# Output stage of a gated delta-rule layer: strip sums, early gating and interleaved spreading of the norm factor

## What was changed

Five things are altered. The sums of the two token halves go to rows 0 to 63 and 64 to 127 of one PSUM bank, not to two banks at rows 0 to 7; the root and the inverse then work on 128 partitions by 260 columns, not on 8 by 520. The sums of all heads are signalled at once at the end, and the squares go to the 8 heads of a dead buffer, not to 3 slots. Norm weight and gate are multiplied into each head in one operation into another dead buffer, four heads of them ahead of the root, and after the spread one multiplication is left. The spread of a head contracts over 64 rows for each token half, with a matrix (`pick`) made in this stage; two heads are spread ahead of the projection, and the other six between the heads of the first two projected tiles. ScalarE runs a one-column Sqrt at the start, and the weight splits stand at other places in the programs of ScalarE and VectorE.

```diff
--- before.py
+++ after.py
@@ -1653,21 +1653,26 @@
 def gdn_out(nc, d, o, g, v):
 
 
+
+
     with ExitStack() as ctx:
         sc = Scope(nc, ctx, "gdno")
         ps = sc.ps("ps", [P, 8, 512])
         w = Weights(sc, KT * P, 3, 3)
         y_hi, y_lo = [sc.sb(n, [P, KT, N], F32R) for n in ("y_hi", "y_lo")]
         proj = OutProjection(sc, g, ps, w, 0, y_hi, y_lo)
-        sq = sc.sb("sq", [P, 3, N])
-        to_row = sc.sb("to_row", [P, GH, GH])
-        rows = sc.sb("rows", [P, N])
+        sq, gated = v.q, v.k
+        to_row = sc.sb("to_row", [P, GH, 64])
+        row_of = sc.sb("row_of", [P, 64])
+        pick = sc.sb("pick", [P, GH, P])
+        rows = sc.sb("rows", [P, H])
         made = sc.sem("made")
         squared = sc.sem("squared")
         summed = sc.sem("summed")
         rooted = sc.sem("rooted")
         inverted = sc.sem("inverted")
         spread = sc.sem("spread")
+        gate_done = sc.sem("gate_done")
         scaled = sc.sem("scaled")
         dve_own = sc.sem("dve_own")
         block = ctx.enter_context(nc.Block())
@@ -1678,36 +1683,42 @@
 
         @block.tensor
         def _(pe):
-            pe.wait_ge(made, 2)
+            pe.wait_ge(made, 1)
             for h in range(GH):
                 pe.wait_ge(squared, h + 1)
                 for u in range(2):
-                    mm = pe.matmul(ps[0:GH, u, 0:H], to_row[:, h, :], sq[:, h % 3, u * H:(u + 1) * H],
+                    mm = pe.matmul(ps[64 * u:64 * u + 64, 0, 0:H], to_row[:, h, :], sq[:, h, u * H:(u + 1) * H],
                                    start=(h == 0), stop=(h == GH - 1))
-                mm.then_inc(summed, 1)
-            pe.wait_ge(inverted, 1)
-            for h in range(GH):
-                if h >= 3:
-                    pe.wait_ge(scaled, h - 2)
+            mm.then_inc(summed, 1)
+
+            def spread_root(h):
+
+                pe.wait_ge(inverted, 1)
+                if h >= 2:
+                    pe.wait_ge(scaled, h - 1)
                 for u in range(2):
-                    mm = pe.matmul(ps[:, 2 + 2 * (h % 3) + u, 0:H], v.spread[:, h, :], rows[:, u * H:(u + 1) * H],
-                                   start=True, stop=True)
+                    half = slice(64 * u, 64 * u + 64)
+                    mm = pe.matmul(ps[:, 4 + 2 * (h % 2) + u, 0:H], pick[half, h, :], rows[half, :], start=True, stop=True)
                 mm.then_inc(spread, 1)
-            pe.wait_ge(scaled, GH - 1)
-            proj.pe(pe, then=lambda: pe.wait_ge(scaled, GH))
+
+            pe.wait_ge(made, 2)
+            spread_root(0), spread_root(1)
+            for kt in range(KT):
+                pe.wait_ge(proj.lo_done, kt + 1)
+                proj.pe_first(pe, kt)
+                if kt + 2 < GH:
+                    spread_root(kt + 2)
+            proj.pe_others(pe)
 
         @block.scalar
         def _(act):
+            act.activation(g.unused[:, 0:1], g.eps[:, 0:1], ACT.Sqrt)
             for h in range(GH):
-                if h >= 3:
-                    act.wait_ge(summed, h - 2)
-                act.activation(sq[:, h % 3, :], v.y[:, h, :], ACT.Square).then_inc(squared, 1)
-            for u in range(2):
-                w.lead(act, u)
-            act.wait_ge(summed, GH)
-            act.wait_ge(made, 2)
-            act.activation(rows[0:GH, :].rearrange("p (h n) -> p h n", h=2), ps[0:GH, 0:2, 0:H], ACT.Sqrt,
-                           bias=g.eps[0:GH, 0:1], scale=1.0 / P).then_inc(rooted, 1)
+                act.activation(sq[:, h, :], v.y[:, h, :], ACT.Square).then_inc(squared, 1)
+            w.lead(act, 0)
+            act.wait_ge(summed, 1)
+            act.activation(rows[:, :], ps[:, 0, 0:H], ACT.Sqrt, bias=g.eps[:, 0:1], scale=1.0 / P).then_inc(rooted, 1)
+            w.lead(act, 1)
             w.lead(act, 2)
             for kt in range(GH):
                 act.wait_ge(scaled, kt + 1)
@@ -1717,26 +1728,35 @@
         @block.vector
         def _(dve):
             own = Steps(dve, dve_own)
-            flat_rows = to_row[:].rearrange("p a b -> p (a b)")
-            dve.memset(rows[:, :], 0.0).then_inc(made, 1)
+            flat_rows = to_row[:, :, :].rearrange("p a b -> p (a b)")
             own.did(dve.memset(flat_rows, 0.0))
+            own.did(dve.tensor_reduce(row_of[:, :], g.ident.rearrange("p (u r) -> p r u", u=2), AX, ALU.add))
             own.settle()
-            dve.memset(flat_rows[:, 0:GH * GH:GH + 1], 1.0).then_inc(made, 1)
-            w.rest(dve, 0), w.rest(dve, 1)
+            dve.memset(flat_rows[:, 0:64 * GH:65], 1.0).then_inc(made, 1)
+            dve.tensor_copy(pick[:, :, :], row_of[:, 0:GH].rearrange("p (h o) -> p h o", o=1)
+                            .to_broadcast([P, GH, P])).then_inc(made, 1)
+
+            def gate(h):
+                dve.scalar_tensor_tensor(gated[:, h, :], v.y[:, h, :], v.norm_g[:, 0:1], v.gate[:, h, :], ALU.mult,
+                                         ALU.mult).then_inc(gate_done, 1)
+
+            for h in range(4):
+                gate(h)
+            w.rest(dve, 0)
             dve.wait_ge(rooted, 1)
-            dve.reciprocal(rows[0:GH, :], rows[0:GH, :]).then_inc(inverted, 1)
+            dve.reciprocal(rows[:, :], rows[:, :]).then_inc(inverted, 1)
+            w.rest(dve, 1)
             for h in range(GH):
                 dve.wait_ge(spread, h + 1)
-                y = v.y[:, h, :]
-                own.did(dve.scalar_tensor_tensor(halves(y), halves(y), v.norm_g[:, 0:1],
-                                                 ps[:, 2 + 2 * (h % 3):4 + 2 * (h % 3), 0:H], ALU.mult, ALU.mult))
-                own.settle()
-                dve.tensor_tensor(y, y, v.gate[:, h, :], ALU.mult).then_inc(scaled, 1)
-                if h:
-                    proj.rest(dve, v.y, h - 1)
+                dve.wait_ge(gate_done, h + 1)
+                dve.wait_ge(squared, h + 1)
+                dve.tensor_tensor(halves(v.y[:, h, :]), halves(gated[:, h, :]), ps[:, 4 + 2 * (h % 2):6 + 2 * (h % 2), 0:H],
+                                  ALU.mult).then_inc(scaled, 1)
+                if h + 4 < GH:
+                    gate(h + 4)
+                proj.rest(dve, v.y, h)
                 if h == 2:
                     w.rest(dve, 2)
-            proj.rest(dve, v.y, GH - 1)
             proj.dve(dve, rests=True)
 
 
```

## What the kernel has to compute

```python
def rmsnorm(x, g):
    xf = x.astype(jnp.float32)
    y = xf * lax.rsqrt(jnp.mean(xf * xf, axis=-1, keepdims=True) + EPS)
    return (y * g.astype(jnp.float32)).astype(x.dtype)
...
    o, S = chunk_gated_delta(q, k, v, beta, g, S0)
    o = rmsnorm(o.astype(h.dtype), norm_g) * jax.nn.silu(gate.reshape(B, T, GDN_HEADS, GDN_DV))
    return o.reshape(B, T, GDN_VW) @ w_out, S.astype(S0.dtype), new_buf
```

## Baseline

| | |
|---|---|
| device time, median of 3 (lowest to highest) | 3374.48 us (3372.79 to 3377.38) |
| the profiled execution: its own time, its span | 3377.42 us, 3375.8 us |
| TensorE busy with matmuls, share of the span | 3055.0 us, 90% |
| VectorE busy | 1840.4 us, 55% |
| ScalarE busy | 1281.6 us, 38% |
| mean granted TensorE clock | 0.954 of full speed |
| output stage in the span, first square to last projection matmul | about 1411 to 1492 us |

### Its profile

One profiled execution on the slowest core, in us unless ns is written; L12 is line 12 of the kernel. 1 busy time (PEld: TensorE's weight loads), 2 busy tenths in 40 slices (PEclk: granted clock), 3 DMA queues, 4 the chain that ended last, 5 costly groups with the idle time before them and its releaser, 6 DMA issues. The chain is left out here.

```text
span 3375.8 us, 73291 instructions
## 1 busy us (share of the span) xinstructions
PE 3055.0 (90%) x30538; PEld 2845.3 (84%) x30538; DVE 1840.4 (55%) x3293; ACT 1281.6 (38%) x2267; POOL 80.5 (2%) x142
## 2 busy tenths in 40 slices
PE   5988889999899788689999888999979889989998
PEld 5975579999899778479999888999979855889997
DVE  3346646646567554456546565654633456566364
ACT  2236534324255322124233493433322255444242
POOL 0002100000000000000000000000000021000000
PEclk9989999999999898689999998999989999999999
DMA  6635314222322001214222322322265453142322
GB/s 189 200 110 167 113 32 168 81 94 74 87 82 82 6 2 58 81 62 150 88 99 73 98 76 70 142 83 100 80 138 190 145 162 109 32 143 90 110 78 78
DMA packets 154543, 339.44 MB, mean 101 GB/s; under 512 B 58884, under 2 KB 93316, under 8 KB 141332
## 3 DMA queue, kind: packets, MB, share of 16 engines
q1 hardware_dynamic: 145300, 296.04, 27.5%
q0 software_dynamic: 7424, 37.76, 3.2%
q10 hardware_dynamic: 1536, 1.60, 0.2%
HBM read 318.40 MB, written 32.12 MB: 104 GB/s over the span
## 5 line engine op out<-in xcount | busy, mean ns | idle before, releaser
L471 PE MATMUL ffn_ps<-ffn_x_hi_sb,ffn_w_hi_sb 128*128 128x260 f32 x2816 | 571.3, 284 | 49.0 <-DVE ffn_w_lo_sb L592 45.8
L471 PE MATMUL ffn_ps<-ffn_x_hi_sb,ffn_w_lo_sb 128*128 128x260 f32 x2816 | 570.3, 284 | 0.0
L471 PE MATMUL ffn_ps<-ffn_x_lo_sb,ffn_w_hi_sb 128*128 128x260 f32 x2816 | 569.9, 284 | 0.0
L471 PEld LDWEIGHTS ffn_ps<-ffn_x_hi_sb,ffn_w_hi_sb 128*128 128x128 f32 x2816 | 437.7, 190 | 51.4 <-DVE ffn_w_lo_sb L592 47.5
L471 PEld LDWEIGHTS ffn_ps<-ffn_x_hi_sb,ffn_w_lo_sb 128*128 128x128 f32 x2816 | 437.3, 190 | 0.0
L471 PEld LDWEIGHTS ffn_ps<-ffn_x_lo_sb,ffn_w_hi_sb 128*128 128x128 f32 x2816 | 436.7, 190 | 0.0
L526 ACT ACTIVATE ffn_w_hi_sb<-ffn_raw_sb 128x2048 fp32r<-128x2048 f32 (+2 forms) x148 | 249.4, 1685 | 338.5 <-PE ffn_ps L471 338.5
L549 ACT ACTIVATE ffn_pre_sb<-ffn_ps 128x520 f32<-128x520 f32 x176 | 106.6, 606 | 600.7 <-PE ffn_ps L471 312.8
L586 DVE TENSOR_TENSOR ffn_w_lo_sb<-ffn_raw_sb,ffn_w_hi_sb 128x2048 fp32r<-128x2048 f32 (+2 forms) x148 | 296.1, 2001 | 44.9 <-ACT ffn_w_hi_sb L526 44.9
L607 DVE SCALAR_TENSOR_TENSOR ffn_conv_sb<-ffn_pre_sb,ffn_conv_w_sb,ffn_conv_sb 128x512 f32<-128x512 f32 x176 | 132.3, 752 | 340.8 <-ACT ffn_conv_sb L551 340.8
L471 PE MATMUL ffn_ps<-ffn_inner_hi_sb,ffn_w_hi_sb 128*128 128x260 f32 x1408 | 284.7, 283 | 6.5 <-DVE ffn_inner_lo_sb L625 3.4
(11 more groups left out here) (484 smaller groups left out, 5798.7 us busy)
## 6 DMA issues: line engine op xcount, KB each, us to landing
ffn_raw_sb<-ffn_w_in SPq DMA_DIRECT2D x84, 1024.0 KB, 4.8
ffn_raw_sb<-ffn_w_out SPq DMA_DIRECT2D x32, 768.0 KB, 4.2
nsa_ring_sb<-sel_pages SPq DMA_DIRECT2D x160, 128.0 KB, 2.5
ffn_raw_sb<-ffn_w_out SPq DMA_DIRECT2D x32, 640.0 KB, 4.0
nsab_page_slot_sb<-cmp_pages SPq DMA_DIRECT2D x64, 256.0 KB
all_xn_t_sb<-cmp_pages SPq DMA_DIRECT2D x64, 256.0 KB
gdnp_w_raw_sb<-gdn_w_in SPq DMA_DIRECT2D x30, 512.0 KB, 3.9
nsab_w_raw_sb<-nsa_w_in SPq DMA_DIRECT2D x28, 512.0 KB, 5.4
```

What stands on the lines that cost most here:

```text
L471: mm = pe.matmul(psf[:, bank + h, 0:H], wp[:, w[0], w[1]:w[1] + P], xp[:, h * H:(h + 1) * H], start=start and k == 0, stop=stop and k == 2)
```

## Forecast, written ahead of the run

The prediction took the stage as a serial chain bounded by when the projection starts. Its terms gave 7.4 us less, 2 us were added for possible overlaps, written as 9.5 us less: 3365.0 us, range 3358 to 3371.

## On the chip

The edit hardly moved the run time (-0.37%).

The changed kernel takes 3362.95 us (median of 6, 3358.04 to 3364.63) against 3374.65 us before (median of 6, 3372.79 to 3377.38). The ratio is 0.9963 with a 95% interval of 0.9951 to 0.9976: 11.7 us faster by the medians, 8 to 16.5 us by the interval. The profiled execution has a span of 3361.7 us.

A forecast was written before the change was run, and what follows sets the result against it.

The forecast's parts named there:

- The stage is a serial chain: Sums, root, inverse, spreading, then projection with TensorE busy without a gap; whatever starts the projection earlier shortens the kernel.
- The inverse falls from 3.39 to 1.78 us: Inverse on 128x260 instead of 8x520: 1.6 us less.
- The wait between inverse and projection: Spreading and scaling ahead of the projection: 16.5 us falls to about 4.3 us, 12.2 us less.
- six spreads at 0.9 us and a gap of 1 us: Costs inside the running projection: six spreads 5.4 us, and the third weight tile's split on VectorE about 1 us.
- Moving the table load of 1.28 us: Sqrt table load moves from behind the sums to ahead of the squares; VectorE's preparation hides only a little of it.
- The two strips of sums may overlap: Sums on TensorE: overlap would save up to 4.5 us of 9.55 us, counted at half a chance.
- The strongest danger: Interleaved spreads waiting for VectorE stall the first two tiles 2 us a head, clock at half: 3375 us; slower 0.04.
- the overlaps: On TensorE, strips of sums up to 4.5 us and row halves of spreads up to 2.7 us, half a chance each.

## Afterwards

### Why the prediction was right, and where its terms were off

The stage is counted from its first weight load to the first weight load of the next stage. The main cause of the gain: the first projection matmul comes 13.1 us after the start of the stage and no longer 32.4 us after it, which is 19.3 us earlier; the first two projected tiles, which now hold six of the eight spreads, take 6.5 us longer (19.1 against 12.6 us, up to the first read of a tile); from there to the next stage both kernels take 43.79 us. The net is 12.8 us in the traces, and the kernel went from 3374.65 to 3362.95 us, ratio 0.9963 (0.9951 to 0.9976). The forecast was 3365.0 us, from 3358 to 3371 us.

About half of the gain is the shorter front (sums in two strips, root and inverse on more partitions, the table load moved, spreads by row halves). A kernel with the new sums, root, inverse and half-row spreads alone had a stage of 82.0 us, against 88.8 us before. The other 6.0 us come from the early gate and the interleaving, and mostly from having both: on the new front the gate alone left 80.0 us, the interleaving alone 81.0 us, and both 76.0 us. These are single traces, and about 1 us of such a difference can be the granted clock, which stayed at 0.50 for different lengths at the start of the projection (2.9 us with both, 5.2 us with the interleaving alone). Interleaving put into the kernel before by itself saved 2.2 us of the stage, with a ratio of 0.9996 (0.9987 to 1.0005): each head then had 2.8 us of VectorE and ScalarE steps between its spread and its matmuls, more than TensorE's 2.3 us for a head (12 matmuls at 0.12 us and four spread records at 0.215 us).

Step by step:

- *The stage is a serial chain, and an earlier projection shortens the kernel.* Right. From the first projected tile on, the two traces agree to 0.01 us.
- *The inverse falls from 3.39 to 1.78 us.* Right: 1.78 us was measured. The 520 columns of 8 rows are laid out as two halves of 260 columns on other partitions, and the cost followed the columns.
- *The wait between inverse and projection falls from 16.5 to about 4.3 us.* Right in kind, 1.2 us too cautious: 3.1 us. The difference lies between the inverse and the first scaling, 1.0 us where it had been 2.2 us, and it has two causes. The two row halves of a spread overlap: at the full clock four records took 0.71 us, against 1.04 us for 128-row spreads in the kernel before with the interleaving alone. And the granted clock was 1.00 in the first spread, after 2.5 us without TensorE work, where it had been 0.50 after 5.4 us without. By these rows the overlap is worth 0.3 us at the full clock; no run separates it from the clock in the other 0.9 us. The forecast did not count on a higher clock there.
- *Against this, six spreads at 0.9 us and a gap of 1 us, 6.4 us in all.* Right in sum, 6.5 us, but by luck: the spreads cost 4.4 us and not 5.4 us, the waits and gaps 2.1 us and not 1 us. A spread between two groups of projection matmuls took 0.73 us of TensorE's time (from 0.24 us after the start of the last pair ahead of it, 1434.08 us, to the next pair at 1435.05 us), six 4.4 us; waits for low parts 1.4 us; the remaining 0.7 us is short gaps that were not taken apart.
- *Moving the table load of 1.28 us saves next to nothing.* Right: between the end of the sums and the root 1.20 us went away, and the first sum started 1.23 us later, because the load now stands ahead of the squares. The Trainium skill's page "ScalarE: Activation LUTs" (What ACT_TABLE_LOAD costs) gives about 1283 ns for the load, as here, and 2.66 us for a whole switch with a drain. The trace of the kernel before shows less than that 2.66 us: the load follows the last weight split at once, and the root starts 1.29 us after the load does.
- *The two strips of sums may overlap, half a chance, up to 4.5 us of 9.55 us.* This is the term that was most mis-sized: it was given half a chance, and it was most of the whole. The sums fell by 4.07 us. With all 128 rows written by each matmul, so that no two could overlap, they took 9.01 us and the stage 80.1 us, so the overlap is 3.5 us of the 4.07. The other 0.5 us fits the granted clock, which was 0.50 in the first 4.7 us of the sums before and in the first 3.6 us in that kernel. The Trainium skill's page "TensorEngine Tiling (Array Packing)" (Key Properties) says that different tiles of the array can load weights and multiply in parallel; the traces agree, with 5.48 us in two 64-column strips against 9.01 us full width.
- *The strongest danger, stalls of 2 us a head and the clock at half through the first two tiles.* It did not come: the waits between heads were 1.4 us in all, and the granted clock was 0.92 over those 19.1 us. The danger was real in another form: with norm weight and gate multiplied in behind the spread, as before, the same tiles took 23.3 us and the stage 81.0 us; waits between heads were 4.1 us, and the clock was at 0.50 for the first 5.2 us of these tiles instead of 2.9 us.

The forecast's own sum has a slip. Without the overlaps it is 7.4 us. Half of 4.5 and of 2.7 us is 3.6 us, which would make 11.0 us; 2 us were added, and the total was written as 9.5 us. Both overlaps happened: 3.5 of 4.5 us in the sums, and in the six spreads inside the projection about 1.0 of 2.7 us (0.73 us each where 0.9 us had been priced). Above the 7.4 us the sums gave 4.1 us, the first spread 1.2 us and the shorter root 0.2 us, and the stage saved 12.8 us. So the mechanism was as forecast, and the stage saved 3.3 us more than the 9.5 us, because the overlap of the sums had been given too little weight and a higher clock in the sums and the first spread had not been counted.

### What to carry to other kernels

Moving small matmuls in between the large ones pays little here (2.2 us of 88.8 us) as long as what hangs behind each of them on the other engines takes longer than TensorE needs for one group, 2.8 against 2.3 us; so first take out of that chain all that does not need its result (here norm weight and gate: putting them back behind the spread cost 5.0 us of the stage once the interleaving was there, part of it a longer stretch at the low clock). For a sum over partitions or a per-row root, spread the columns over the partitions: two 64-column strips ran at the same time on TensorE (5.48 against 9.01 us), and the inverse cost by columns (1.78 us for 260, 3.39 us for 520). Where a step may or may not overlap on an engine, its whole price decides the sum, so look for a row that shows it before giving it half a weight.

### What the runs showed of the hardware beyond that

Matmuls on different halves of the array overlapped in both directions: two output strips of 64 rows (5.48 against 9.01 us for 32 records), and two contractions over 64 rows (four records in 0.71 us, where four records over 128 rows took 1.04 us in the kernel before with the interleaving alone, both at a granted clock of 1.00). The granted clock was 0.50 in the first 2.9 us of the projection, after 3.1 us at 0.92 in which TensorE was busy for 1.15 us; in the kernel before it was 0.59 in the first 3.9 us of the projection. So both kernels paid for a slow start of the projection, about 1.5 us each by an estimate from these stretches, and this was not part of the gain. The clock in front of the projection was part of it: a shorter pause ahead of the first spread (2.5 against 5.4 us) went with a clock of 1.00 there and not 0.50.
